# Twelve instead of eight taps of a depthwise convolution on TensorE, and one accumulation per channel tile on VectorE

### What is the reference?

```python
def conv_mixer(h, buf, w_in, dw_w, dw_b, ln_g, ln_b, w_out):
    a, gl, z = jnp.split(h @ w_in, 3, axis=-1)
    v = a * jax.nn.sigmoid(gl)
    vp = jnp.concatenate([buf.astype(v.dtype), v], axis=1)
    c = lax.conv_general_dilated(vp, dw_w[:, None, :].astype(vp.dtype), window_strides=(1,), padding="VALID",
                                 dimension_numbers=("NWC", "WIO", "NWC"), feature_group_count=D_CONV) + dw_b
    c = jax.nn.silu(layer_norm(c, ln_g, ln_b))
    y = (c * jax.nn.silu(z)) @ w_out
    return y, vp[:, -CONV_STATE:]
```

### Which lines change?

TensorE takes 12 taps of each of the first 15 tiles instead of 8 (three stacks of four shifts instead of two); the last tile keeps its 24. Of the other 19, tap 1 is one multiplication on ScalarE (a copy with a scale by partition, into `acc`), and VectorE does the other 18 in two sums in turn: the even taps into a PSUM bank, the odd ones into `acc` in SBUF. There are no far taps any more: VectorE waits at the end of a tile for TensorE's taps of the same tile, adds them to one sum, and then adds the two sums into `C`. One count, `conv_step`, takes the place of two. The last tile now ends with two additions in place of one.

```diff
--- before.py
+++ after.py
@@ -36,14 +36,12 @@
 CT = DC // P
 TAPS = 31
 STATE = TAPS - 1
-PTAPS = 8
+PTAPS = 12
 PTAPS_LAST = 24
 NSH = 4
 NCG = 4
 GW = NP_ + PTAPS_LAST - NSH
-BTAPS = 7
-ATAPS = TAPS - PTAPS - BTAPS
-BSTEPS = BTAPS + 1
+CSTEPS = TAPS - PTAPS + 1
 EPS = 1e-6
 HEADS, HD, GROUPS = 16, 64, 4
 HPG = HEADS // GROUPS
@@ -66,9 +64,9 @@
 BASE = 16512
 
 
-def kept_steps_to(c):
-
-    return BSTEPS * c + 1 if isinstance(c, int) and c == CT - 1 else BSTEPS * (c + 1)
+def conv_steps_to(c):
+
+    return CSTEPS * (c + 1) - (PTAPS_LAST - PTAPS if isinstance(c, int) and c == CT - 1 else 0)
 
 
 def reaches(i, n):
@@ -241,6 +239,10 @@
         def prompt_of(i):
             return ps[:, 2 * i:2 * i + 2, 0:TA]
 
+        def tap_sum(i):
+
+            return ps[:, 7] if i == 0 else acc[:]
+
         def windows(ap, n):
 
             return bass.AP(ap.tensor, ap.offset, [list(ap.ap[0]), [1, NSH], [1, n]])
@@ -258,6 +260,7 @@
         taps_in = sem("taps_in")
         wrep_in = sem("wrep_in")
         g_in = sem("g_in")
+        acc_set = sem("acc_set")
         state_in = sem("state_in")
         wA_in = [sem(f"wA_in{i}") for i in range(2)]
         wC_in = [sem(f"wC_in{i}") for i in range(3)]
@@ -290,8 +293,7 @@
         tail_kept = sem("tail_kept")
         tap_set = sem("tap_set")
         v_ready = sem("v_ready")
-        near_step = sem("near_step")
-        kept_step = sem("kept_step")
+        conv_step = sem("conv_step")
         pool_step = sem("pool_step")
         c_summed = sem("c_summed")
         mean_ready = sem("mean_ready")
@@ -586,7 +588,7 @@
 
             def add_to_mean(c):
 
-                pe.wait_ge(kept_step, kept_steps_to(c))
+                pe.wait_ge(conv_step, conv_steps_to(c))
                 pe.wait_ge(pool_step, 7 * c + 7)
                 add_up(0, C[:, c, :], c == 0, c == CT - 1).then_inc(c_summed, 1)
 
@@ -594,7 +596,7 @@
                 pe.wait_ge(diag_ready, c + 1)
                 pe.wait_ge(g_in, 16 * NCG * (c + 1))
                 if reaches(c, 1):
-                    pe.wait_ge(kept_step, BSTEPS * c)
+                    pe.wait_ge(conv_step, CSTEPS * c)
                 for q, d in enumerate(diags):
                     for j in range(NCG):
                         mm = nc.tensor.matmul(ps[32 * j:32 * j + 32, 6], d[:, j, :], G[:, j, NSH * q:NSH * q + NP_],
@@ -1084,6 +1086,10 @@
                         src = VP[32 * j:32 * j + 32, par, TAPS - PTAPS_LAST:TAPS - PTAPS_LAST + width]
                         act.dma_start(G[:, j, 0:width], windows(src, width)).then_inc(g_in, 16)
                 act.wait_ge(v_ready, 2 * c + 2)
+                act.wait_ge(tap_set, c + 1)
+                if reaches(c, 1):
+                    act.wait_ge(conv_step, CSTEPS * c)
+                nc.scalar.activation(tap_sum(1), VP[:, par, 1:1 + NP_], ACT.Copy, scale=tapc[:, par, 1:2]).then_inc(acc_set, 1)
                 nc.scalar.activation(ctail[:, c, :], VP[:, par, NP_:NP_ + STATE], ACT.Copy).then_inc(tail_kept, 1)
                 act.wait_ge(z_done, c + 1)
                 nc.scalar.activation(Z1[:, c, 0:NP_].rearrange("p (b t) -> p b t", b=2), prompt_of(2), ACT.Silu)
@@ -1311,26 +1317,7 @@
             dve.wait_ge(state_in, 16)
             dve.wait_ge(pads_set, 1)
 
-            def near_tap(c, par, k, last):
-
-                src, w = VP[:, par, k:k + NP_], tapc[:, par, k:k + 1]
-                if k == 0:
-                    op = nc.vector.tensor_scalar(ps[:, 7], src, w, tapc[:, par, TAPS:TAPS + 1], ALU.mult, ALU.add)
-                else:
-                    dve.wait_ge(near_step, ATAPS * c + k)
-                    op = nc.vector.scalar_tensor_tensor(acc[:] if k == last else ps[:, 7], src, w, ps[:, 7],
-                                                        ALU.mult, ALU.add)
-                op.then_inc(near_step, 1)
-
-            def far_tap(c, par, j):
-
-                k = ATAPS + j
-                dst = C[:, c, 0:NP_] if j == BTAPS - 1 else ps[:, 6]
-                dve.wait_ge(kept_step, BSTEPS * c + j + 1)
-                nc.vector.scalar_tensor_tensor(dst, VP[:, par, k:k + NP_], tapc[:, par, k:k + 1], ps[:, 6],
-                                               ALU.mult, ALU.add).then_inc(kept_step, 1)
-
-            def tile(c, par, ntaps=ATAPS):
+            def tile(c, par, dtaps=TAPS - PTAPS):
                 if reaches(c, 2):
                     dve.wait_ge(pool_step, 7 * c - 7)
                 nc.vector.tensor_copy(tapc[:, par, :], taps[:, c, :]).then_inc(tap_set, 1)
@@ -1345,17 +1332,24 @@
                                         sig[:, par, NP_:T].rearrange("p (s t) -> p s t", s=SEQS),
                                         ALU.mult).then_inc(v_ready, 1)
 
-                if reaches(c, 1):
-                    dve.wait_ge(near_step, ATAPS * c)
-                    dve.wait_ge(taps_done, c)
-                    nc.vector.tensor_tensor(ps[:, 6], acc[:], ps[:, 6], ALU.add).then_inc(kept_step, 1)
-                    dve.wait_ge(kept_step, BSTEPS * (c - 1) + 1)
                 dve.wait_ge(tap_set, c + 1)
                 dve.wait_ge(v_ready, 2 * c + 1)
-                for k in range(ntaps):
-                    near_tap(c, par, k, ntaps - 1)
-                    if k < BTAPS and reaches(c, 1):
-                        far_tap(c - 1, 1 - par, k)
+                for k in range(dtaps):
+                    src, w = VP[:, par, k:k + NP_], tapc[:, par, k:k + 1]
+                    if k == 0:
+                        nc.vector.tensor_scalar(tap_sum(0), src, w, tapc[:, par, TAPS:TAPS + 1], ALU.mult, ALU.add).then_inc(conv_step, 1)
+                    elif k >= 2:
+                        if k == 3:
+                            dve.wait_ge(acc_set, c + 1)
+                        else:
+                            dve.wait_ge(conv_step, CSTEPS * c + max(k - 2, 1))
+                        nc.vector.scalar_tensor_tensor(tap_sum(k % 2), src, w, tap_sum(k % 2), ALU.mult, ALU.add).then_inc(conv_step, 1)
+                dve.wait_ge(conv_step, CSTEPS * c + dtaps - 2)
+                dve.wait_ge(taps_done, c + 1)
+                nc.vector.tensor_tensor(tap_sum(1), tap_sum(1), ps[:, 6], ALU.add).then_inc(conv_step, 1)
+                dve.wait_ge(conv_step, CSTEPS * c + dtaps)
+                nc.vector.tensor_tensor(C[:, c, 0:NP_], tap_sum(0), tap_sum(1), ALU.add).then_inc(conv_step, 1)
+                dve.wait_ge(conv_step, CSTEPS * c + dtaps + 1)
 
             tile(0, 0)
             tile(1, 1)
@@ -1364,9 +1358,6 @@
                 tile(2 * j + 1, 1)
             tile(CT - 2, 0)
             tile(CT - 1, 1, TAPS - PTAPS_LAST)
-            dve.wait_ge(near_step, ATAPS * (CT - 1) + TAPS - PTAPS_LAST)
-            dve.wait_ge(taps_done, CT)
-            nc.vector.tensor_tensor(C[:, CT - 1, 0:NP_], acc[:], ps[:, 6], ALU.add).then_inc(kept_step, 1)
 
 
             dve.wait_ge(c_summed, CT)
@@ -1807,7 +1798,7 @@
             nc.gpsimd.memset(hs[:].rearrange("p v g (s c) -> p (v g s) c", c=16)[:, :, NCS:16], 0.0).then_inc(pads2_set, 1)
             pool.wait_ge(tok_done, 5)
             pool.wait_ge(store_p, 16)
-            pool.wait_ge(kept_step, kept_steps_to(CT - 1))
+            pool.wait_ge(conv_step, conv_steps_to(CT - 1))
             nc.gpsimd.memset(vcd[:], 0.0)
             nc.gpsimd.memset(qblk[:], 0.0).then_inc(zeros_set, 1)
```

### What does the profiler show before the change?

The page is one execution under the profiler, slowest core; times in us unless marked ns, Lnnn a source line. Parts: engine busy times, 40 slices in busy tenths (PEclk is TensorE's granted clock), DMA queues, the critical chain, the costliest instruction groups (busy, mean ns, idle before and its releaser), DMA issues.

```text
span 1013.6 us, 19064 instructions
## 1 busy us (share of the span) xinstructions
PE 952.2 (94%) x7028; PEld 813.7 (80%) x7028; DVE 628.9 (62%) x1458; ACT 393.2 (39%) x777; POOL 337.2 (33%) x330
## 2 busy tenths in 40 slices
PE   4999999999999869998899998999689999999995
PEld 3999899989998649998899778999667776765584
DVE  4779888898898587321751311153788888864303
ACT  5433333333343294331421111244477777751001
POOL 1667766766777486010110000000323323200000
PEclk9999999999999979999899999999889999999987
DMA  9335434543452721350355006221360000142002
GB/s 357 104 108 151 161 105 115 155 148 104 124 170 62 251 104 54 115 212 1 129 148 140 1 1 236 83 66 61 103 240 1 1 1 1 69 174 110 2 1 88
DMA packets 43015, 107.87 MB, mean 106 GB/s; under 512 B 20674, under 2 KB 21730, under 8 KB 38530
## 3 DMA queue, kind: packets, MB, share of 16 engines
q1 hardware_dynamic: 42658, 106.32, 32.1%
q10 hardware_dynamic: 288, 0.54, 0.2%
HBM read 81.87 MB, written 12.17 MB: 93 GB/s over the span
## 4 chain that ended last, share of the span: by engine, by line
PE 83%; DVE 7%; issue 3%; ACT 3%; POOL 3%; DMA 0%; DVEq 0%; ACTq 0%
PE ps L577 53%; PE ps L978 7%; PE ps L866 5%; PE ps L600 3%; POOL C L1790 3%; PE ps L754 3%; PE ps L854 2%; PE ps L843 1%; PE ps L845 1%; DVE KL L1543 1%; DVE C L1377 1%; PE ps L862 1%; PE ps L818 1%; PE ps L546 1%; DVE SX L1574 1%
## 5 line engine op out<-in xcount | busy, mean ns | idle before, releaser
L577 PE MATMUL ps<-Hh,ringAh 128*128 128x256 f32 (+1 forms) x768 | 161.0, 291 | 4.6 <-DVE Xl L1298 4.6
L1321 DVE SCALAR_TENSOR_TENSOR ps<-VP,tapc,ps 128x512 f32<-128x512 f32 x215 | 161.9, 753 | 4.0
L577 PE MATMUL ps<-Hh,ringAl 128*128 128x256 f32 (+1 forms) x768 | 159.2, 288 | 0.0
L577 PE MATMUL ps<-Xl,ringAh 128*128 128x256 f32 (+1 forms) x768 | 158.0, 287 | 0.0
L1753 POOL TENSOR_TENSOR ringAl<-ringA,ringAh 128x1024 fp32r<-128x1024 f32 x48 | 114.7, 2392 | 103.7 <-ACT ringAh L1056 96.4
L577 PEld LDWEIGHTS ps<-Hh,ringAh 128*128 128x128 f32 x768 | 123.1, 189 | 17.5 <-issue 17.5
L577 PEld LDWEIGHTS ps<-Xl,ringAh 128*128 128x128 f32 x768 | 123.8, 189 | 0.0
L577 PEld LDWEIGHTS ps<-Hh,ringAl 128*128 128x128 f32 x768 | 122.9, 189 | 0.0
L866 PE MATMUL ps<-PTB,V 128*128 128x512 f32 (+3 forms) x256 | 91.0, 439 | 2.5 <-ACT PTB L1237 2.1
L577 PE MATMUL ps<-Hh,ringEh 128*128 128x256 f32 (+1 forms) x384 | 83.7, 301 | 7.1 <-DVE ringEl L1420 4.6
L577 PE MATMUL ps<-Hh,ringEl 128*128 128x256 f32 (+1 forms) x384 | 82.3, 297 | 0.0
(11 more groups left out here) (240 smaller groups left out, 1973.5 us busy)
## 6 DMA issues: line engine op xcount, KB each, us to landing
ringA<-in_w_a SPq DMA_DIRECT2D x16, 1536.0 KB, 6.8
G<-VP SPq DMA_DIRECT2D x60, 258.0 KB, 4.8
ringE<-in_w_f SPq DMA_DIRECT2D x24, 512.0 KB, 3.6
ringC<-in_w_c SPq DMA_DIRECT2D x8, 1024.0 KB, 5.7
cache_cmp<-in_cache_cmp SPq DMA_DIRECT2D x32, 128.0 KB, 2.8
cache_sel<-in_cache_sel SPq DMA_DIRECT2D x16, 256.0 KB, 3.0
cache_win<-in_cache_win SPq DMA_DIRECT2D x1, 4096.0 KB, 15.0
out_win_s<-in_win_state SPq DMA_DIRECT2D x1, 4032.0 KB, 18.8
```

Of the source, the lines that this page charges most:

```text
L577: mm = nc.tensor.matmul(dst, w, x[:, cols], start=begins, stop=ends)
L1321: op = nc.vector.scalar_tensor_tensor(acc[:] if k == last else ps[:, 7], src, w, ps[:, 7], ALU.mult, ALU.add)
```

### How fast was the old version?

| what | value |
|---|---|
| time, median of 3 (lowest to highest) | 1013.74 us (1012.96 to 1015.42) |
| profiled execution: time, span | 1015.42 us, 1013.6 us |
| busy share of the span: PE, VectorE, ScalarE, GpSimd | 94%, 62%, 39%, 33% |
| TensorE's granted clock, mean over the span | 0.964 |
| VectorE near taps (L1321) in all | 215 instructions, 161.9 us busy, 753 ns each |
| VectorE far taps (L1330) in all | 90 instructions, 67.5 us busy, 750 ns each |

### Did it help?

New time over old: 1.0097, so slower.

| | before | after |
|---|---|---|
| time, median (lowest to highest), 4 runs each | 1013.95 us (1012.96 to 1015.42) | 1023.87 us (1022.68 to 1025.22) |
| span of the profiled execution | 1013.6 us | 1022.0 us |
| a tile's period (start of `add_taps` to the next) | 20.0 us | 20.86 us |
| first product `VP` to the last one (16 tiles) | 34.8 to 333.8 us | 35.3 to 347.1 us |
| last `VP` to the mean of the norm | 333.77 to 353.08 us | 347.09 to 362.56 us |

The changed kernel takes 1.0097 times as long (95% interval 1.008 to 1.0114), 9.9 us more. In it L579 are the projections, L602 the matmuls of `add_taps`, L548 the sums for the norm, L1346 VectorE's tap steps, L1349 and L1351 the two additions at a tile's end.

A forecast was written before the change was run, and what follows sets the result against it. The prediction took TensorE to set the convolution stage's pace: +13.5 us for one more stack in 15 tiles, -3.2 us at the stage's end, sum +10.3 us, so 1024 us, between 1020 and 1028.5 us.

The forecast's parts named there:

- TensorE is the pace and VectorE's relief buys nothing: Steady convolution stage: PE busy all 19.9 us of a tile's period, VectorE 17.3 to 17.5 us, so relieving VectorE gains nothing.
- The 19.9 us that the prediction gives for a period: Steady convolution stage: the predicted period of one tile, with PE busy for all of it at a granted clock of 1.00.
- The term of 0.93 us a stack: TensorE's taps of one tile: two stacks of four shifts hold PE for 1.85 us, so one stack costs 0.93 us.
- a forecast of +13.5 us: Convolution stage: one stack more on TensorE in each of 15 tiles, 15 x 0.9 = +13.5 us.
- VectorE's new wait for the same tile's taps would not reach TensorE: Tile's end: VectorE's sums take some 14 us, TensorE's taps come after about 15, additions 1.4; next projection ends after 20.
- The return at the end of the stage: Last tile: no far-tap wait (-2.8 us), six stacks at full clock (-1.1 us), a second addition (+0.7 us); together -3.2 us.
- the forecast 0.7 us: Stage's end: the second addition behind the last taps costs +0.7 us, as the one before took 0.69 us.
- The forecast of +10.3 us: Whole kernel: +13.5 us for the added stacks less 3.2 us at the stage's end, so 1024 us.

### Why was the prediction right?

The main cause: TensorE sets the pace of the convolution stage, and the change gives it 0.86 us more in each of 15 tiles. With the third stack of shifts alone, on the old order of VectorE's work, the kernel took 1026.8 us against 1014.0 us before (+12.8 us). With the new order of VectorE's and ScalarE's work and the third stack's matmuls left out it took 1011.0 us (-3.1 us). The two differences add up to +9.7 us, and the change measured +9.9 us (1013.95 to 1023.87 us, ratio 1.0097, 95% interval 1.008 to 1.0114).

- That TensorE is the pace and VectorE's relief buys nothing: right. PE (TensorE's matmuls) was busy for the whole of a tile's 20.0 us before and the whole of 20.86 us after, at a granted clock of 1.00. With VectorE loaded for only 31 to 37 of 50 us (third stack alone) and for 46.6 to 47.8 of 50 us (third stack left out) the period was 20.87 and 20.01 us: it follows the stacks, not VectorE. The 19.9 us that the prediction gives for a period are the length of a stretch that begins 0.13 us behind the taps' start; from start to start it is 20.01 us, and nothing in the forecast hangs on it.
- The term of 0.93 us a stack, taken as half of the 1.85 us of two stacks: slightly too large. (The forecast multiplied 15 by 0.9, which gives 13.5 us; with 0.93 it would have been 13.9 us.) The third stack cost 0.86 us (2.71 us for three), because 1.85 us also holds about 0.13 us that is paid once (1.85 - 2 x 0.86). From the first tile's product to the last one's the stage grew from 299.0 to 311.8 us, +12.8 us against a forecast of +13.5 us. The Trainium skill, "TensorEngine Tiling (Array Packing)", section "Key Properties", says that different tiles of the array can run matmuls in parallel, and that a change of tiling mode drains the array. The trace is in line with the first: a stack is 8 instructions of 592 ns each, on four strips of 32 columns, in 0.86 us, so between five and six run at a time, where the projections' instructions of 0.29 us, which take the whole array, follow each other every 0.125 us, two to three at a time. A drain at the change of mode would fit the 0.13 us: the last tile's six stacks, which in the changed kernel stand between sums of the same 32-column form, took 5.15 us from their start to that of the next sums (355.04 to 360.19 us), which is 6 x 0.86 us with nothing on top. No run changes the mode alone, so the cause is not shown.
- That VectorE's new wait for the same tile's taps would not reach TensorE: right in its outcome, but the sum behind it failed. It put VectorE's work on a tile at about 14 us up to the wait, at 0.66 us a step, with TensorE's taps done after about 15 us. In the tile read here VectorE needed 17.4 us from the start of its product to the wait (221.89 to 239.29 us), and the taps had ended some 3 us before, so the wait was for nothing. Steps on the sum in SBUF took 1.31 us on average instead of 0.75 us, so VectorE was busy 18.8 to 18.9 us of 20.86 us, more than before the change, though it ran four tap and merge steps fewer. It still had 1.3 to 1.6 us to spare ahead of each next product. With all steps on one sum in PSUM they took 0.756 us and the kernel 1024.5 us: the miss cost no time, but it ate the slack that the prediction counted on. With the third stack left out the slack was 0.4 to 0.7 us, and once, in the second tile, TensorE waited 0.55 us for weights that GpSimd had prepared late.
- The return at the end of the stage: right in kind, a little larger than forecast (3.8 us where 3.2 us was forecast). From the last tile's product to the norm's mean the kernel before took 19.31 us and the changed one 15.47 us. The wait of 2.81 us for the last far taps is gone. The 48 instructions of the last taps took 5.33 instead of 6.69 us: before, PE had idled for 2.81 us, and its granted clock was 0.58 on average in the 3.4 us that followed (344.6 to 348.0 us), most of it at the lower of its two levels (1.2 GHz instead of 2.4 GHz); after, there was no pause and the clock stayed at 1.00. The second addition cost less than the forecast 0.7 us: VectorE went from its first addition to the mean in 2.06 us instead of 1.55 us, +0.5 us. The third stack alone, which kept the old order, had the same wait of 2.81 us and 7.05 us for the last taps.
- What is left over: +12.8 - 3.8 = +9.0 us in the stage, against +9.9 us between the medians. The two profiled executions differ by 8.4 us (spans of 1013.6 and 1022.0 us): 0.5 us ahead of the first product (34.8 to 35.3 us), +9.0 us in the stage, and -1.1 us behind the norm's mean, where 660.5 us became 659.4 us. In the other three kernels these two parts took 34.6 to 35.7 us and 658.0 to 660.6 us, and the runs of the changed kernel spread over 2.5 us, so the 0.9 us is within what varies from run to run, and its cause stays open. The forecast of +10.3 us was 1.3 us above what the stage shows; that it came within 0.4 us of the measured difference is partly luck.

### What carries over to other kernels?

Work moved off an engine that isn't the pace is worth nothing, and work moved onto the one that is costs its full marginal time: multiply one instance's added time by the number of instances before anything else. Ends of loops are priced apart: the last tile's chain, and a clock that fell in a pause there, can give back a third of what the loop costs. Before a running sum goes from PSUM to SBUF, look at what GpSimd does at that time.

### What did the runs show of the hardware?

- A VectorE instruction with both tensor inputs in SBUF waited for GpSimd. Steps of VectorE's running sum, 128x512 float32, with one input in PSUM took 745 ns; with both in SBUF they took between 739 and 2439 ns, 1309 ns on average, and GpSimd's instructions got longer as well (128x248: 774 to 1016 ns). The Trainium skill, "SBUF — State Buffer", section "SBUF: two separate sides", says that a VectorE instruction with two SBUF inputs contends with a GpSimd instruction that reads SBUF, and that the second to start waits for all of the first. The trace agrees, in both directions: a step that started at 236.29 us, 0.5 us behind an instruction of GpSimd of 2.39 us that ended at 238.17 us, took 2.42 us, until 238.71 us; and GpSimd's next instruction of the same kind, from 238.13 us on, took 2.86 us instead of 2.39.
- A copy of 128x32 from SBUF to SBUF on VectorE waited in the same way. It took 182 ns on average in the changed kernel and 763 ns with all taps in one PSUM sum, where it fell behind the GpSimd instruction that makes the low part of the weights. From the timelines of GpSimd and VectorE of that kernel:

```profile
215.79 2.41 POOL L1741 TENSOR_TENSOR ringAl<-ringA,ringAh 128x1024 fp32r<-128x1024 f32 x1 [1.67 <-ACT ringAh L1058]
...
217.58 0.65 DVE L1323 COPY tapc<-taps 128x32 f32 x1 [0.24 <-DVE C L1348]
```

  GpSimd's instruction ends at 218.20 us and the copy at 218.23 us.
